# Attention's opening: norm means by column groups, one root chain, swapped tiles loaded one by one

**Trace summary.** One profiled execution on the slowest core, in us unless ns is written; L12 is line 12 of the kernel. 1 busy time (PEld: TensorE's weight loads), 2 busy tenths in 40 slices (PEclk: granted clock), 3 DMA queues, 4 the chain that ended last, 5 costly groups with the idle time before them and its releaser, 6 DMA issues.

```text
span 1978.0 us, 25682 instructions
## 1 busy us (share of the span) xinstructions
PE 1773.2 (90%) x9298; PEld 1407.9 (71%) x9298; DVE 1337.1 (68%) x1407; ACT 1011.1 (51%) x1526; POOL 642.8 (32%) x354
## 2 busy tenths in 40 slices
PE   4898999999899997889899898976899999999993
PEld 3777786788788776756588787764677777777772
DVE  2586875885787582587544356125888888888885
ACT  4243443453353351457675422223677777777771
POOL 5147646755763791100144432211011101110100
PEclk7899999999999997779999998977999999999997
DMA  3242434335243458402265463145899999999995
GB/s 114 68 124 85 123 99 115 112 110 152 75 131 104 122 148 225 101 20 93 99 213 156 149 233 118 64 191 181 297 360 373 369 379 365 379 371 370 373 372 204
DMA packets 229595, 382.58 MB, mean 193 GB/s; under 512 B 14784, under 2 KB 176832, under 8 KB 204928
## 3 DMA queue, kind: packets, MB, share of 16 engines
q1 hardware_dynamic: 220416, 364.23, 54.6%
q0 software_dynamic: 7168, 12.60, 1.9%
q10 hardware_dynamic: 1920, 4.51, 0.7%
HBM read 338.63 MB, written 55.25 MB: 199 GB/s over the span
## 4 chain that ended last, share of the span: by engine, by line
PE 42%; DVE 2%; DMA 2%; issue 2%; ACT 1%; POOL 1%; DVEq 0%; SPq 0%; ACTq 0%; POOLq 0%
PE bank L2142 27%; PE bank L181 9%; PE bank L2150 1%; PE bank L1834 1%; PE bank L1835 1%; PE bank L1836 1%; DMA e_raw<-y_rows 1%; PE bank L2169 1%; PE bank L1594 0%; DMA e_x<-h_rows,slot_row 0%; PE bank L1854 0%; PE bank L527 0%; DVE e_w_low L2130 0%; POOL w_w_low L519 0%; DMA ssm_zs<-projected 0%
## 5 line engine op out<-in xcount | busy, mean ns | idle before, releaser
L2130 DVE TENSOR_TENSOR e_w_low<-e_raw,e_w_high 128x2048 fp32r<-128x2048 f32 x190 | 426.5, 2285 | 62.1 <-ACT e_w_high L2126 62.1
L519 POOL TENSOR_TENSOR w_w_low<-w_raw,w_w_high 128x1024 fp32r<-128x1024 f32 x92 | 251.6, 2736 | 454.7 <-ACT w_w_high L514 454.7
L181 PE MATMUL bank<-h_high,w_w_high 128*128 128x256 f32 x960 | 337.7, 352 | 32.1 <-ACT ssd_conv_in L798 16.8
L2126 ACT ACTIVATE e_w_high<-e_raw 128x2048 fp32r<-128x2048 f32 x190 | 349.7, 1914 | 0.0
L181 PE MATMUL bank<-h_low,w_w_high 128*128 128x256 f32 x960 | 328.2, 342 | 0.0
L181 PE MATMUL bank<-h_high,w_w_low 128*128 128x256 f32 x960 | 327.7, 341 | 0.0
L181 PEld LDWEIGHTS bank<-h_high,w_w_high 128*128 128x128 f32 x960 | 187.4, 195 | 66.6 <-issue 30.8
L2142 PE MATMUL bank<-e_w_high,e_xT_high 128*96 128x512 f32 x512 | 206.6, 403 | 3.2 <-DVE e_xT_low L2223 1.6
L2142 PE MATMUL bank<-e_w_high,e_xT_low 128*96 128x512 f32 x512 | 203.5, 397 | 0.0
L2142 PE MATMUL bank<-e_w_low,e_xT_high 128*96 128x512 f32 x512 | 202.4, 395 | 0.0
L942 DVE SCALAR_TENSOR_TENSOR ssd_xc<-ssd_conv_in,ssd_conv_p,ssd_xc 128x774 f32<-128x774 f32 x144 | 194.7, 1352 | 10.8
(11 more groups left out here) (295 smaller groups left out, 3497.9 us busy)
## 6 DMA issues: line engine op xcount, KB each, us to landing
e_raw<-in_w_gate SPq DMA_DIRECT2D x64, 1024.0 KB, 7.3
e_raw<-in_w_up SPq DMA_DIRECT2D x64, 1024.0 KB, 7.7
e_raw<-in_w_down SPq DMA_DIRECT2D x64, 1024.0 KB, 6.9
w_raw<-in_w_in SPq DMA_DIRECT2D x68, 512.0 KB, 4.1
ssd_decays<-decay_sums SPq DMA_DIRECT2D x48, 512.0 KB, 6.5
projected<-ssd_side SPq DMA_DIRECT2D x36, 384.0 KB, 2.5
w_raw<-in_w_out_ssm SPq DMA_DIRECT2D x16, 512.0 KB, 4.2
y_ssd<-ssd_y SPq DMA_DIRECT2D x24, 256.0 KB, 2.4
```

What stands on the lines that cost most here:

```text
L181: last = pe.matmul(out, lhs[k][a], rhs[k][b], start=(k == 0 and m == 0), stop=(k == n - 1 and m == 2))
L519: pool.tensor_tensor(self.pair[u].low[:, :, :], self.raw[u][:, :, :], self.pair[u].high[:, :, :].bitcast(F32), ALU.subtract).then_inc(self ...
L2126: act.activation(pair[n].high[:, :], core.raw[c][:, :], ACT.Copy).then_inc(high_ok, 1)
L2130: dve.tensor_tensor(pair[n].low[:, :], core.raw[c][:, :], pair[n].high[:, :].bitcast(F32), ALU.subtract).then_inc(low_ok, 1)
```

**Timings so far.**

| What | Before |
|---|---|
| Time, median of 3 runs | 1978.99 us |
| The profiled execution: time, span | 1979.94 us, 1978.0 us |
| Busy share of the span: TensorE, VectorE, ScalarE, GpSimd | 90%, 68%, 51%, 32% |
| Mean granted TensorE clock, of full speed | 0.939 |
| First matmul of attention | at 756.51 us |
| First work of the stage behind attention that the chain of waits names | at 983.32 us |

**Reference program.**

```python
proj = h @ w_in
q, k, v, z, xbc, dt_f, dt_b, gate_a, gate_s = jnp.split(proj, split_points, axis=-1)
q = q.reshape(b, s, N_KV_HEADS, Q_PER_KV, HEAD_DIM)      # 4 x 4 heads of 64
k = k.reshape(b, s, N_KV_HEADS, HEAD_DIM)                # 4 heads of 64
v = v.reshape(b, s, N_KV_HEADS, HEAD_DIM)
q = apply_rope(rmsnorm(q, q_norm), cos, sin)
k = apply_rope(rmsnorm(k, k_norm), cos, sin)
attn = window_attention(q, k, v, attn_sink.reshape(N_KV_HEADS, Q_PER_KV))
```

**Change tried.** Seven edits, all in attention's opening and the constants that it reads.

1. The means: an indicator block of 32 columns is now the weight and 256 columns of squares the moving side, one matmul for each of four tiles, into four blocks of 32 partitions of one bank. Three such passes (keys, queries 0 to 3, queries 4 to 7) accumulate, for each of three parts of 256 tokens: 9 times 4 matmuls in place of 9 times 8.
2. Means now lie by head on partitions; epsilon is added, and six transposes turn them back to token rows.
3. One root chain for both sequences, behind all nine squares.
4. The loads: keys by head (4), swapped keys by head and quarter (16, before 4), swapped queries by tile and quarter (32, before 4).
5. TensorE multiplies pieces 0 and 1 whole before the first mean; then means and half pieces in turn.
6. The spread roots have three buffers in place of one.
7. All four query pairs of the second sequence are rotated in the loop, in groups 0 to 3 (before: two in the opening, two in groups 0 and 1).

```diff
-    SQUARES = [("k", 0, 0, 4), ("q", 0, 0, 4), ("q", 0, 4, 4), ("k", 1, 0, 2), ("k", 1, 2, 2)]
-    SQUARES += [("q", 1, 2 * j, 2) for j in range(4)]
-    FIRST_MEANS, LATE_Q = 3, 4
+    PART, MEAN_BANK = SEQS[0], (4, 5, 3)
+    SQUARES = [(r, part) for r in (2, 0, 1) for part in range(TOK // PART)]
+    LATE_Q = 4
...
-                for half in range(2):
-                    sp.dma_start(core.k_both[half * HD:(half + 1) * HD, :, :], k_rows).then_inc(k_in, 16)
+                for kv in range(HKV):
+                    k = rows(k_row + kv * HD, HD).unsqueeze(0).to_broadcast([2, HD, TOK])
+                    sp.dma_start(core.k_both[:, kv, :], k).then_inc(k_in, 16)
...
-                for at in range(0, P, HALF):
-                    sp.dma_start(q_sw[at:at + HALF, :, :], q_rows[at ^ HALF:(at ^ HALF) + HALF, :, :])\
-                        .then_inc(q_sw_in, 16)
+                for n in range(NQT):
+                    for at in range(0, P, HALF):
+                        sp.dma_start(q_sw[at:at + HALF, n, :], rows(n * P + (at ^ HALF), HALF)).then_inc(q_sw_in, 16)
...
-                        for j, t in enumerate(tiles_of(s)):
-                            part = square[n % 2][:, i * SEQS[s] + j * P:i * SEQS[s] + (j + 1) * P]
-                            last = pe.matmul(core.bank[4 + s][:, t * MW + column:t * MW + column + 2], part,
-                                             core.late[:, at:at + 2], start=True, stop=True)
+                    for j in range(HKV):
+                        last = pe.matmul(core.bank[MEAN_BANK[part]][j * HALF:(j + 1) * HALF, 0:PART],
+                                         core.late[:, at:at + HALF], square[n % 2][:, j * PART:(j + 1) * PART],
+                                         start=(r == 2), stop=(r == 1))
...
+                def mean_transposes():
+
+                    pe.wait_ge(rows_ok, 1)
+                    for t in range(NT):
+                        bank, at = (4, t * P) if t < 4 else (5, (t - 4) * P)
+                        last = pe.transpose(core.bank[bank][:, at:at + P], mean_rows[:, t * P:(t + 1) * P], core.ident)
+                    last.then_inc(mean_tr, 1)
...
+                unit(1, 1, 0, KD)
                 pe.wait_ge(late_in, 16)
-                for n in range(FIRST_MEANS):
+                for n in range(len(SQUARES)):
                     means(n)
-                    unit(1, 1, 2 * n, 2 * n + 2)
-                unit(1, 1, 6, KD)
+                    if n == 2:
+                        unit(2, 0, 0, KD // 2)
+                    if n == 5:
+                        unit(2, 0, KD // 2, KD)
                 pe.wait_ge(v_in, 16)
-                for j in range(NV):
-                    v_transposes(j)
-                    unit(2, 0, 4 * j, 4 * j + 4)
-                for n in range(FIRST_MEANS, FIRST_MEANS + 4):
-                    means(n)
-                    unit(2, 1, 2 * (n - FIRST_MEANS), 2 * (n - FIRST_MEANS) + 2)
-                for j, n in enumerate(range(FIRST_MEANS + 4, len(SQUARES))):
-                    means(n)
-                    unit(3, 0, 4 * j, 4 * j + 4)
+                v_transposes(0)
+                unit(2, 1, 0, KD // 2)
+                mean_transposes()
+                v_transposes(1)
+                unit(2, 1, KD // 2, KD)
+                unit(3, 0, 0, KD)
                 pe.wait_ge(v_ok, NV)
                 for r in range(NT // 2):
                     spread_roots(r)
-                    if r < 2:
-                        unit(3, 1, 4 * r, 4 * r + 4)
+                unit(3, 1, 0, KD)
...
+                def mean_plus():
+                    dve.wait_ge(mean_mm, len(SQUARES))
+                    for part, bank in enumerate(MEAN_BANK):
+                        last = dve.tensor_scalar(mean_rows[:, part * PART:(part + 1) * PART], core.bank[bank][:, 0:PART],
+                                                 EPS, None, ALU.add)
+                    last.then_inc(rows_ok, 1)
...
                 rotated("k", 0, 0, HKV, 1)
-                mean_plus(0)
-                rotated("k", 1, 0, HKV, FIRST_MEANS + 2)
-                refined(0)
-                rotated("q", 0, 0, NQT, FIRST_MEANS).then_inc(q_ok, 1)
-                rotated("q", 1, 0, 2, FIRST_MEANS + 3).then_inc(q_ok, 1)
-                mean_plus(1)
-                rotated("q", 1, 2, 2, FIRST_MEANS + 4).then_inc(q_ok, 1)
-                for t in tiles_of(0):
-                    k_normed(t)
-                refined(1)
-                for t in tiles_of(1):
+                rotated("k", 1, 0, HKV, 3)
+                mean_plus()
+                mean_by_row()
+                rotated("q", 0, 0, NQT, len(SQUARES)).then_inc(q_ok, 1)
+                refined()
+                for t in range(NT):
                     k_normed(t)
...
-                    if g < LATE_Q - 2:
-                        rotated("q", 1, 4 + 2 * g, 2, FIRST_MEANS + 5 + g).then_inc(q_ok, 1)
+                    if g < LATE_Q:
+                        rotated("q", 1, 2 * g, 2, len(SQUARES)).then_inc(q_ok, 1)
                     evict(g)
```

More of the change, by code:

```diff
@@ L87 @@
 C_HEADS = C_SIN + NPOS
-C_N = C_HEADS + 4
+C_N = C_HEADS + 3 * HALF
 P_GMIX, P_GSSM, P_CONV = 0, KD, KD + DI // P
@@ L114, in pack_constants @@
     c[:, C_SIN:C_SIN + NPOS] = np.where(i[:, None] % HD < HALF, -np.sin(ang), np.sin(ang))
-    c[i, C_HEADS + i // HD] = 1.0 / HD
-    c[:, C_HEADS + 2:C_HEADS + 4] = 0.5 / HD
+    for r in range(2):
+        c[i, C_HEADS + (HALF + 2) * r + i // HD] = 1.0 / HD
+    c[:, C_HEADS + 2 * HALF + 4] = 0.5 / HD
     c[:, C_R4:C_R4 + NG] = NG - np.arange(NG)
@@ L1042, in attention @@
     WROW = 1 + WIDE
-    MW = HQ + 2 * HKV
+    MW = 5
     def window(t):
@@ L1077, in attention @@
         square = [buffers[:, SQ + u * 2 * PT:SQ + (u + 1) * 2 * PT] for u in range(2)]
-        spread = buffers[:, SPREAD:K_COS].rearrange("p (t n c) -> p t n c", t=2, n=HKV)
+        spread = [part.rearrange("p (t n c) -> p t n c", t=2, n=HKV) for part in (buffers[:, SPREAD:K_COS], *square)]
+        mean_rows = square[1][:, 0:TOK]
         k_cos, k_sin = buffers[:, K_COS:K_COS + NPOS], sb("att_k_sin", [P, NPOS])
         gain_sw = sb("att_gain_sw", [P, NQT + NKT])
-        mean, rstd, part = (sb(f"att_{n}", [P, NT, MW]) for n in ("mean", "rstd", "part"))
+        mean, rstd, part = (sb(f"att_{n}", [P, NT, HKV, MW]) for n in ("mean", "rstd", "part"))
         q_scale = sb("att_q_scale", [P, NT, HQ])
@@ L1089, in attention @@
         q_in = [sem(f"att_q_in{u}") for u in range(2)]
-        sq_ok, mean_mm, mean_ok, root_ok, rstd_ok = (
-            sem("qkv_sq_ok"), sem("qkv_mean_mm"), sem("qkv_mean_ok"), sem("qkv_root_ok"),
+        sq_ok, mean_mm, rows_ok, mean_tr, mean_ok, root_ok, rstd_ok = (
+            sem("qkv_sq_ok"), sem("qkv_mean_mm"), sem("qkv_rows_ok"), sem("qkv_mean_tr"),
+            sem("qkv_mean_ok"), sem("qkv_root_ok"),
             sem("qkv_rstd_ok"))
@@ L1099, in attention @@
             sem("att_t_mm"), sem("att_t_free"), sem("att_pv_mm"), sem("att_o_ok"))
-        def of(kind):
-            return core.k_both if kind == "k" else core.qk
         def tiles_of(s):
@@ L1113, in _, with rows @@
             def _(sp):
-                k_rows = core.projected[HQ * HD:HQ * HD + HKV * HD, :].rearrange("(n d) t -> d n t", d=HD)
-                q_rows = core.projected[0:HQ * HD, :].rearrange("(n p) t -> p n t", p=P)
-                v_rows = core.projected[HQ * HD + HKV * HD:HQ * HD + 2 * HKV * HD, :].rearrange("(n p) t -> p n t", p=P)
-                for half in range(2):
-                    sp.dma_start(core.k_both[half * HD:(half + 1) * HD, :, :], k_rows).then_inc(k_in, 16)
+                def rows(at, n):
+                    return core.projected[at:at + n, :]
+                k_row, v_row = HQ * HD, HQ * HD + HKV * HD
+                for kv in range(HKV):
+                    k = rows(k_row + kv * HD, HD).unsqueeze(0).to_broadcast([2, HD, TOK])
+                    sp.dma_start(core.k_both[:, kv, :], k).then_inc(k_in, 16)
                 for u in range(2):
                     tiles = slice(u * NQT // 2, (u + 1) * NQT // 2)
-                    sp.dma_start(core.qk[:, tiles, :], q_rows[:, tiles, :]).then_inc(q_in[u], 16)
-                for at in range(0, P, HALF):
[L1124 to L1127, removed]
-                    sp.dma_start(q_sw[at:at + HALF, :, :], q_rows[at ^ HALF:(at ^ HALF) + HALF, :, :])\
-                        .then_inc(q_sw_in, 16)
+                    sp.dma_start(core.qk[:, tiles, :], rows(u * HQ * HD // 2, HQ * HD // 2).rearrange("(n p) t -> p n t", p=P))\
+                        .then_inc(q_in[u], 16)
+                for kv in range(HKV):
+                    for at in range(0, P, HALF):
+                        sp.dma_start(k_sw[at:at + HALF, kv, :], rows(k_row + kv * HD + (at % HD ^ HALF), HALF)).then_inc(k_sw_in, 16)
+                sp.dma_start(vx, rows(v_row, HKV * HD).rearrange("(n p) t -> p n t", p=P)).then_inc(v_in, 16)
+                for n in range(NQT):
```

(69 more changed lines are left out.)

**Estimate beforehand.** Attention's opening was taken as bound by a chain through several engines; -16 us for an earlier loop start and +3.6 us for rotations gave -12.4 us of 1979, so 1966.5 us, range 1956 to 1978 with 8 chances in 10.

**Effect.** Change in run time: +1.0%.

The kernel after took 1998.4 us (median of 4 runs, 1996.68 to 2000.03) against 1978.51 us before in the same series: a ratio of 1.0105, 95% interval 1.0088 to 1.0122. It is slower, about 20 us where 12.4 us less were forecast.

A forecast was written before the change was run, and what follows sets the result against it.

The forecast's parts named there:

- 55 at 0.67 us: Attention's opening: 55 load issues instead of 13, at 0.67 us each, last 37 us from about 757 us, ending before 806 us.
- the old landing: Attention's opening: swapped keys land as before at 787.3 us, and the first query rotation waits for swapped queries until 806.2 us.
- The prediction's own way to a slower time: Small loads move fewer bytes per second, swapped queries land 16 us later, rotations fully paid: about 1986 us; slower by over 0.3%: 0.09.
- A loop start 16 us sooner: End of attention's opening: six key tiles spread and normed near 821 us instead of 837, worth -16 us.
- The mean matmuls: TensorE in the opening: 36 matmuls at 0.28 us, about 10 us, replace 72 covering 23.6 us; last mean near 795 us.
- two more query rotations in the loop: VectorE in attention's loop: two more query pairs cost 7.3 us, half of it hidden, so +3.6 us.
- the shift would reach the end: Stages behind attention start when it ends, so all of the 12.4 us gain should reach the end.

**Why the prediction was wrong.**

**The main cause.** The keys' new load form is slow, and it stands first in the queue. Each of the four loads reads a head's 64 rows twice by a broadcast dimension of 2 in front, the slowest dimension of the side that is read. While they ran, 51 GB/s moved and 0.13 of the DMA engines' time was busy; before, with the keys' and the next loads running, it was 294 GB/s and 0.99. The keys' squares started 41.6 us behind the first key load's issue in place of 13.3 us, the swapped keys and queries, issued behind them on the same queue, came later too, and attention's opening, from the first issue of a key load to VectorE's first reduction of scores, took 96.7 us in place of 83.1. With the keys' two old loads put back and all else of the change kept, the kernel took 1968.7 us in place of 1998.4: 0.9970 of the kernel before (0.9953 to 0.9987). With the new key loads alone in the kernel before, it took 2014.65 us, 1.0189 (1.0150 to 1.0229).

**The mechanism.** The size of the dimension in front sets the rate: 51 GB/s with 2, 103 GB/s with 4, 275 GB/s with 16, at the same number of bytes and of loads. Re-reading is not the cost, since sixteenfold reading was about as fast as plain loads (246 GB/s for two), and neither is the number of loads: with eight plain key loads, 59 loads on the queue, the kernel took 1968.38 us. The Trainium skill has a rule for this, in "DMA: Bandwidth & Descriptors", section "Why a DMA increments its semaphore by 16 and not by 1": a load is shared among the largest number of engines, up to 16, that divides the slowest dimension larger than 1 of both sides. By that rule 2, 4 and 16 of the 16 engines run, a share of 0.13, 0.25 and 1 (an estimate from the page's rule). The traces agree: 0.13 with 2 against 128 partitions, 0.29 in a stretch with 4 that holds some other traffic too, and full use with 16.

**The step that failed.** The prediction priced the loads by the number of their issues, 55 at 0.67 us, and concluded "so I keep the old landing": the swapped keys at 787.3 us, the swapped queries at 806.2 us. That sum took an issue as a fixed cost and a byte as equally fast in every form. Neither held: the key loads moved at 51 GB/s, the four key issues alone took 17.75 us, 4.4 us each, and the swapped keys landed near 817 us, the swapped queries near 831 us. With the keys' two old loads and the swapped tiles still loaded one by one, VectorE started on them at 787.4 and 803.2 us, near the forecast, and the 53 issues lasted 34.4 us, where 55 had been priced at 37. So the number of issues was priced about right, and the form of the key loads was not priced at all. The prediction's own way to a slower time blamed small loads that move fewer bytes per second, with swapped queries 16 us late and about 1986 us. That was the right kind of cause but the wrong load: the swapped queries, loaded one by one, landed 3.8 us earlier than by four loads when the keys were out of the way (one execution each), though the times do not resolve it (0.9970 against 0.9973). The 1986 us was nearer to the result, by a load that was not the one blamed.

**The opening, with the loads out of the way.** A loop start 16 us sooner was forecast. With all loads as before, the opening was 73.4 us in place of 83.1, 9.7 us less; with only the keys' loads put back, 69.5 us, 13.6 us less. Then the chain came as predicted, means no longer binding and the swapped queries setting the rotation, down to keys normed by 820.7 us against 821 forecast. That the end agrees to 0.3 us is partly luck: the queries landed 3 us sooner than assumed, and one of the three rotation operations took 4.27 us in place of 2.29. What was overlooked is the order on TensorE: the wide half (24 matmuls on 512 tokens) of the last piece of the input projection in the opening had been moved behind the transposes of the spread roots, and VectorE waited 5.14 us for the first scores. With that half piece ahead of the transposes the opening fell to 63.1 us and the kernel took 1964.13 us, 0.9925 (0.9902 to 0.9948). So a good load form alone would not have made the forecast right: 0.9970 is a gain of 5.9 us, about half of the 12.4 us.

**The mean matmuls.** 10 us were forecast for 36 of them, on the ground that they have the shape of the attention values' matmuls. They do not: their weights have 32 columns, those of the values' matmuls 64. They cover 5.1 us in the kernel with the keys' loads put back (23.6 us for the 72 before), and 6.6 us in the kernel after. That term was about twice too large, and it did not matter, as the means had ceased to bind: VectorE read them with no idle time.

**The loop.** 3.6 us were forecast for two more query rotations in the loop, half of their 7.3 us hidden. The loop, from the first to the last score reduction, grew by 5.2 us. With the keys by two loads, two of the four rotations back in the opening shortened it from 132.2 to 126.4 us, by 5.8 us, so about four fifths of the 7.3 us were paid. The term was mis-sized and its sign right.

**The end.** That the shift would reach the end held: from the last score reduction to the end of the span both kernels take nearly the same, 1011.2 and 1009.8 us.

**What to carry to other kernels.**

Price a load by its rate and not only by its issue: look at the dimension in front of the side that is read (the side that is written was not varied here), and at the busy share of the DMA engines while it runs. A load with a small dimension in front, placed first in a queue, delays all that is issued behind it. Where a chain is shortened, look also at what was moved behind it: 5 us of the gain lay behind a half piece that could have run in an idle stretch, and the versions with the half piece first or with two rotations back in the opening, both with the plain key loads, took 1964.13 and 1962.43 us, 0.9925 and 0.9920 of the kernel before.

**What the runs showed of the hardware that was not expected.**

Issues on one queue are not of a fixed price: 0.7 us each for two plain key loads, 4.4 us each for four with a dimension of 2 in front, about 1.2 us each with a dimension of 4. The two plain query loads issued behind them took 6.1 us each behind the dimension of 2, 0.7 us each before. That the slow loads ahead hold an issue up fits these figures; what in the queue does it was not tested.

VectorE and GpSimd hinder one another. With the keys by two loads, the half piece first and the four late query rotations on GpSimd, VectorE's root operations took 2.2 to 2.5 us in place of 0.22 to 0.28 us, as long as one operation of GpSimd (2.34 to 2.40 us), and with the rotations begun behind the normed keys groups of four softmax divisions took up to 9.25 us in place of 1.14 us. The score reductions, which read PSUM and the mask, stayed at 0.54 us. So the 6.3 us that the loop won with the rotations begun early were lost again in the opening: 0.9929 of the kernel before (1960.13 us), and 0.9946 (1966.36 us) with them begun behind the normed keys, against 0.9925 (1964.13 us) with none on GpSimd. The kernel after shows it too: GpSimd starts an operation of 2.34 us at 835.71 us, and VectorE's last operation of the first query rotation, from 835.92 us, takes 4.28 us in place of 2.29. The Trainium skill, "SBUF — State Buffer", section "Who interferes with whom", says that the two engines share a pair of ports as an exclusive lock for a whole instruction. The times agree with that, since each hindered operation waits out one of the other engine. No run here tells the lock from another cause.
